# Later cache copies, earlier squares, and gate weight sums on VectorE in a four-layer trunk

**Profile.** How to read it: one execution, slowest core, us unless ns; L and a number is a source line. 1 busy time by engine, 2 the same in 40 slices (tenths; PEclk the granted TensorE clock), 3 DMA queues, 4 the chain that set the end, 5 groups by cost and what they waited for, 6 DMA issues and landing times.

```text
span 3135.2 us, 59256 instructions
## 1 busy us (share of the span) xinstructions
PE 3009.1 (96%) x22638; PEld 2802.1 (89%) x22638; DVE 1979.8 (63%) x3811; ACT 1202.0 (38%) x2650; POOL 716.8 (23%) x643
## 2 busy tenths in 40 slices
PE   9999999877999999997999999999999999999999
PEld 7877878756999999997898989888889999999999
DVE  6564736566777887777331313167667877787776
ACT  6343436634343433334122221345434443443432
POOL 0000001003444244443000000011112544324441
PEclk9999999978999999999999999999999999999999
DMA  6222256576323232222223132286763222232221
GB/s 231 94 95 90 80 178 186 149 266 256 138 94 108 82 108 94 106 95 86 87 86 115 58 130 96 99 275 203 232 196 116 108 94 107 92 122 98 98 103 67
DMA packets 162522, 400.83 MB, mean 128 GB/s; under 512 B 19792, under 2 KB 72176, under 8 KB 137960
## 3 DMA queue, kind: packets, MB, share of 16 engines
q1 hardware_dynamic: 134984, 200.20, 19.0%
q0 software_dynamic: 27360, 198.19, 17.9%
HBM read 324.37 MB, written 101.76 MB: 136 GB/s over the span
## 4 chain that ended last, share of the span: by engine, by line
PE 82%; DVE 5%; DMA 5%; ACT 2%; SPq 2%; issue 2%; POOL 1%; DVEq 0%; ACTq 0%; POOLq 0%
PE ps L1420 33%; PE ps L1660 25%; PE ps L1442 18%; DMA ret_s<-zS 2%; PE ps L1558 1%; PE ps L1690 1%; DMA raw<-in_w 1%; PE ps L1433 1%; DMA chunk<-g_cols 1%; PE ps L1519 1%; PE ps L1837 1%; PE ps L1537 1%; PE ps L1832 0%; DVE sc L2004 0%; ACT sc L1031 0%
## 5 line engine op out<-in xcount | busy, mean ns | idle before, releaser
L1420 PE MATMUL ps<-hidH,wHL 128*128 128x260 f32 (+1 forms) x2816 | 521.2, 283 | 22.0 <-DVE xT L2280 16.5
L1442 PE MATMUL ps<-wHL,hH 128*128 128x512 f32 x1664 | 525.7, 397 | 3.9 <-DVE qn L1974 2.5
L1420 PEld LDWEIGHTS ps<-hidH,wHL 128*128 128x128 f32 x2816 | 440.1, 189 | 24.2 <-DVE xT L2280 18.4
L1420 PE MATMUL ps<-hidL,wHL 128*128 128x256 f32 (+1 forms) x1408 | 396.9, 282 | 0.0
L1442 PEld LDWEIGHTS ps<-wHL,hH 128*128 128x128 f32 x1664 | 310.5, 188 | 84.2 <-issue 10.4
L1420 PE MATMUL ps<-hH,wHL 128*128 128x344 f32 x1536 | 368.5, 322 | 13.2 <-DVE hL L1890 11.3
L2280 DVE TENSOR_TENSOR xT<-ps,xT 128x260 f32<-128x260 f32 (+1 forms) x704 | 275.9, 419 | 88.3 <-PE ps L1420 85.7
L1442 PE MATMUL ps<-wHL,hL 128*128 128x512 f32 x832 | 329.5, 396 | 0.0
L1884 DVE TENSOR_TENSOR wHL<-raw,wHL 128x2048 fp32r<-128x2048 f32 x55 | 126.4, 2298 | 312.3 <-ACT wHL L932 312.1
L550 POOL DMA_DIRECT2D raw<-in_w x144 | 80.2, 557 | 939.0 <-DVE wHL L2217 340.5
L1420 PEld LDWEIGHTS ps<-hH,wHL 128*128 128x128 f32 x1536 | 267.5, 189 | 16.6 <-issue 12.1
(11 more groups left out here) (293 smaller groups left out, 5856.5 us busy)
## 6 DMA issues: line engine op xcount, KB each, us to landing
raw<-in_w POOLq DMA_DIRECT2D x188, 1024.0 KB, 5.1
qkv_rows<-ot SPq DMA_DIRECT2D x72, 256.0 KB, 2.0
zS<-in_state_in SPq DMA_DIRECT2D x32, 512.0 KB, 4.7
ret_s<-zS SPq DMA_DIRECT2D x32, 512.0 KB, 5.1
kv_s<-in_cache SPq DMA_DIRECT2D x2, 8160.0 KB
qkv<-qkv_rows SPq DMA_DIRECT2D x48, 256.0 KB, 4.3
g_cols<-rw SPq DMA_DIRECT2D x48, 172.0 KB, 2.4
v_rows<-rw SPq DMA_DIRECT2D x32, 256.0 KB, 2.1
```

Source lines behind the costliest of these rows:

```text
L1420: mm = pe.matmul(out, lhs[k][a], rhs[k][b], start=(k == 0 and q == 0), stop=(k == n - 1 and q == 2))
L1442: mm = pe.matmul(ps[:, b, :], x_[:, kc, c0:c0 + P], w_[:, s, kc % 4 * AW:(kc % 4 + 1) * AW], start=(kc == 0 and q == 0), stop=(kc == KC - ...
```

**Timings so far.**

| what | value |
|---|---|
| time, median of 3 runs | 3141.06 us (3131.3 to 3141.91) |
| the profiled execution | 3136.87 us, its span 3135.2 us |
| TensorE matmul busy | 3009.1 us (96%) |
| VectorE / ScalarE / GpSimd busy | 1979.8 (63%) / 1202.0 (38%) / 716.8 us (23%) |
| weight load raw<-in_w, 1024 KB, x188 | median 5.1 us from issue to landing |
| cache copies kv_s<-in_cache | two of 8160 KB, one of 4064 KB |
| DMA share, TensorE clock in 735 to 770 us | 0.64, 1.00 |
| DMA share, TensorE clock in 770 to 790 us | 0.94, 0.66 |
| TensorE busy in 770 to 790 us | 9.28 of 20 us |
| TensorE busy, clock in 2440 to 2460 us | 15.00 of 20 us, 0.91 |
| VectorE add of 128x512 f32 (line 2108) | 0.68 us |

**Computes.**

```python
def swiglu(h, w_gate, w_up, w_down):
    return (jax.nn.silu(h @ w_gate) * (h @ w_up)) @ w_down

for i in range(DEPTH):                      # DEPTH = 2
    hp, hs = rmsnorm(xp, mix_norm[i]), rmsnorm(xs, mix_norm[i])
    # i = 0: dilated window attention, new key/value rows; i = 1: retention
    ...
    xp, xs = xp + yp, xs + ys
    xp = xp + swiglu(rmsnorm(xp, ffn_norm[i]), f_w_gate[i], f_w_up[i], f_w_down[i])
    xs = xs + swiglu(rmsnorm(xs, ffn_norm[i]), f_w_gate[i], f_w_up[i], f_w_down[i])
# among the outputs: each sample cache, shifted by one row, with the new row at its end
new_bufs.append(cat[:, T:])
```

**Modification.** Four things move. The copies of the carried cache rows wait until turns 1, 4 and 7 of layer n = 1 have made their products, and the copies of new rows until turns 11, 12 and 13 have (the second half's first three). ScalarE makes the first four of the eight squares of layer n = 1's first half ahead of the last cut of the attention output. The buffers of squares and of their sum lie one tile further. In the first turn of each layer (h = 1), the four subtractions of the gate blocks for turn 1 go from GpSimd to VectorE, right after its token sums; there VectorE then makes two gated products ahead of the low cut of those sums, and spreads the low cuts of the token sums out between the others.

```diff
-    sq1 = aHF[:, 2, :].rearrange("p (b t) -> p b t", b=2)
-    acc1 = aHF[:, 3, :]
+    sq1 = aHF[:, 3, :].rearrange("p (b t) -> p b t", b=2)
+    acc1 = aHF[:, 4, :]
...
                 load(0, 1, r0 + 1, old)
-                pool.wait_ge(f_prod, at(PRODS, 7, 0, n0))
-                combinations(0, r0 + 1, n0 + 1, 0, True)
                 load(0, 0, r0 + 2, old)
...
             for g in range(G):
+                sp.wait_ge(f_prod, PRODS * (2 + 3 * g))
                 sp.dma_start(kv_s[g][:, 0:kv_s[g].shape[1] - 1, :], kv_cache[g][:, 1:, :]).then_inc(copied, 16)
 
             for g in range(G):
                 n = kv_p[g].shape[0]
+                sp.wait_ge(f_prod, PRODS * (12 + g))
...
-            act.wait_ge(b_out, 1)
-            act.activation(oH[:, :, 0:NS], ps[:, 7, 0:4 * NS].rearrange("p (c t) -> p c t", c=4), ACT.Copy).then_inc(o_hi, 1)
-
-            def f_squares(n, h, sq_, j0=None):
+            def f_squares(n, h, sq_, j0, ks):
...
+            f_squares(1, 1, sq1, J_WO, range(KC // 2))
+            act.wait_ge(b_out, 1)
+            act.activation(oH[:, :, 0:NS], ps[:, 7, 0:4 * NS].rearrange("p (c t) -> p c t", c=4), ACT.Copy).then_inc(o_hi, 1)
...
-                f_squares(n, 1, sq1, j0)
+                f_squares(n, 1, sq1, j0, range(KC // 2 if n == 1 else 0, KC))
...
+            def gate_sums(r0, n0):
+
+                b11, b21, b22, b12 = (raw[:, 0, b * BW:(b + 1) * BW] for b in range(4))
+                dve.wait_ge(f_prod, at(PRODS, 7, 0, n0))
+                dve.wait_ge(raw_loaded[0], at(16, 16, 1, r0))
+                tt(w_gate_f[:, 3, 1, :], b12, b11, ALU.subtract).then_inc(f_comb, 9)
+                tt(w_gate_f[:, 5, 1, :], b22, b12, ALU.subtract).then_inc(f_comb, 1)
+                dve.wait_ge(f_comb, at(8, 1, 1, n0))
+                tt(w_gate_f[:, 4, 1, :], b22, w_gate_f[:, 3, 1, :], ALU.subtract).then_inc(f_comb, 1)
+                dve.wait_ge(f_comb, at(8, 3, 1, n0))
+                tt(w_gate_f[:, 6, 1, :], b21, w_gate_f[:, 4, 1, :], ALU.subtract).then_inc(f_comb, 1)
+
             def plain_turn(n, h, r0, n0):
...
                 fourth_sum(n, h)
+                if h:
+                    gate_sums(r0, n0)
                 cut_plain(0, n0 + 1, 0)
-                cut_combined(0, r0 + 1, 0)
-                a_lo(n, h, 0)
-                a_lo(n, h, 1)
+                if not h:
+                    cut_combined(0, r0 + 1, 0)
+                    a_lo(n, h, 0)
+                    a_lo(n, h, 1)
                 plain_gated(h, n0, 0, 0)
                 plain_gated(h, n0, 0, 3)
+                if h:
+                    cut_combined(0, r0 + 1, 0)
+                    a_lo(n, h, 0)
                 hidden_lo(h, n0, 0, HIDDEN[0], 0, 0, 0)
                 hidden_lo(h, n0, 0, HIDDEN[1], 3, 1, 0)
                 plain_gated(h, n0, 0, 2)
                 plain_gated(h, n0, 0, 1)
+                if h:
+                    a_lo(n, h, 1)
```

More of the change, by code:

```diff
@@ L1085, in _ @@
             act.activation(oH[:, :, cols], ps[:, 6, :].rearrange("p (c t) -> p c t", c=4), ACT.Copy).then_inc(o_hi, 1)
-            act.wait_ge(b_out, 1)
-            act.activation(oH[:, :, 0:NS], ps[:, 7, 0:4 * NS].rearrange("p (c t) -> p c t", c=4), ACT.Copy).then_inc(o_hi, 1)
-            def f_squares(n, h, sq_, j0=None):
+            def f_squares(n, h, sq_, j0, ks):
                 before, cols, wide = squares_before(stat(n, h)), slice(HALF0[h], HALF0[h] + 2 * HALF_W[h]), 2 * HALF_W[h]
-                for k in range(KC):
-                    if j0 is not None:
-                        act.wait_ge(drained[(j0 + KC + k) % NB], drain(j0 + KC + k))
+                for k in ks:
+                    act.wait_ge(drained[(j0 + KC + k) % NB], drain(j0 + KC + k))
                     if k >= 2:
```

**Effect.** About level: a run takes 0.15% more time than it did.

The changed kernel took 3142.48 us (median of 20 runs, 3138.57 to 3148.02) against 3139.34 us for the kernel before (20 runs, 3131.3 to 3141.91): a ratio of 1.0015, 95% interval 1.0009 to 1.0022. It is slower by 0.15%. Nothing of the forecast gain arrived, yet the trace shows that most of it was made and then lost again.

A forecast was written before the change was run, and what follows sets the result against it. The prediction took TensorE to bound the kernel, idling only at a few joints. Gains of 7 + 14 + 4 + 4 = 29 us, less 1 us for the moved copies, gave 28 us: 3113 us, with 3101 to 3126 us 8 times in 10.

The forecast's parts named there:

- most slots are refilled some 20 us ahead of their use and only one or two loads meet each copy: Copies beside turns 2, 5 and 8: a load may take up to 24 us longer, yet only 1 us is taken off.
- The strongest way to the other side: Moved copies hold up the steady turns: three TensorE delays of 24.2 us add 73 us, 29 taken away, about 3185 us.
- Taking the copies away from the first turn, 14 us: Layer n = 1, sums of squares to turn 1's up products: 70.9 us against layer n = 3's 56.6, so 14 us go.
- The early squares, 7 us: Layer n = 1: four early squares start GpSimd some 6 us sooner; about 7 of TensorE's 7.4 us wait goes.
- The gate sums on VectorE, 4 us a layer: Start of turn 1, both layers: subtractions cost VectorE about 2.7 us but replace about 6 us of waiting; 4 us gained each.

**Why the prediction was wrong.**

The prediction was 3113 us, a gain of 28 us; the kernel came out slower by 0.15% (1.0009 to 1.0022). The main cause: the two 8160 KB cache copies, moved beside turns 5 and 8 of the first SwiGLU layer, held the 1 MB weight loads of those turns for 22.0 to 30.9 us in place of 5.1. The up load, which took 26.07 and 26.02 us, came too late for its use, and TensorE fell behind by 15.3 and 14.3 us. With the three copies left out the kernel took 3113.49 us, ratio 0.9923 (0.9907 to 0.994); with the same copies at the same places, but in runs of 2 KB, it took 3116.58 us, ratio 0.9933 (0.9917 to 0.995).

**The step that failed: "most slots are refilled some 20 us ahead of their use and only one or two loads meet each copy", and 1 us taken off for it.** All three loads of a turn met the copy. The margin of 20 us holds for the gate slot (19.5 us from issue to first use in a usual turn) and the down slot (26.8 us), not for the up slot: GpSimd issues that load behind the four gate subtractions, 9.2 us before its own first up subtraction of the next turn, and 5.1 us of that is the load itself. Some 4 us were spare, the load came 21 us late, and 17 of them reached GpSimd, which began the up subtractions 26.2 us after the issue. TensorE waited about 9 us for what hangs on them, and about 2 us for VectorE, which the late down load had held up; the rest of the 15 us I put down to matmuls at a lower clock (a granted 0.67 in the 20 us around the wait). The item measured 29 us, not 1. That is the whole gain that had been forecast.

The place of the load in GpSimd's program is part of the cause. VectorE's low cuts of the up block ended at 884.24 us, and the load was issued only at 889.23, after the gate subtractions. Issued ahead of them it would have had some 5 us more, an estimate from these two times; that order was not tried.

**The strongest way to the other side was named rightly, and priced too high.** It said that each of three copies would delay TensorE by the full 24.2 us, the slow load's 29.33 us less the usual 5.1, 73 us in all. Two did, by 15 us each, since part of the lateness was taken up on the way: of 21 us, 17 reached GpSimd and about 9 TensorE. The first copy, of half the size (4064 KB), cost nothing in TensorE's waits: it was issued at 773.09 us and its 4.16 MB had moved by 796 us, while the up load of that turn was issued only at 795.30, landed in 6.1 us, and the up subtractions waited there for TensorE.

**Taking the copies away from the first turn, 14 us: right in kind, somewhat high.** The 14 us were read as the difference of the two layers' first turns. With the copies moved and nothing else, the stretch from the sum of squares to turn 1's up products fell from 70.9 to 59.0 us, by 12 us; the same kernel was slower as a whole (3155.15 us, ratio 1.0054, 1.0037 to 1.007), because the two stalls outweigh it.

**The early squares, 7 us: right in size, but not all of it in the wait.** The forecast was that about 7 us of TensorE's 7.4 us wait for the sum of squares goes; 4.9 us of it went, down to 2.5 us. With the squares put back the kernel was at 1.0035 against 1.0015, which is 6.3 us (2 to 10 us by the intervals). What the wait leaves over comes from the clock, at least in part: in 700 to 716 us it was 0.72 to 0.78 in the traces with the long wait and 0.89 to 1.00 in those with the short one, and the 76 matmuls behind the wait took 14.9 us against 12.5 to 14.1.

**The gate sums on VectorE, 4 us a layer: right in kind, probably too high.** With them back on GpSimd the kernel was at 1.0030 against 1.0015, 4.7 us for the two layers together (0.6 to 8.9 us by the intervals); in the second SwiGLU layer the first turn became 1.8 us shorter (54.8 us from the sums of squares to turn 1's up products, 56.6 us before). The wait moved rather than vanished. The timeline of the second SwiGLU layer's turn 1 in the kernel after (start us, us, instruction, idle before and its releaser):

```profile
2440.75 1.92 ACT L1143 ACTIVATE w_gate<-w_gate_f 128x2048 fp32r<-128x2048 f32 x1 [2.23 <-DVE w_gate_f L2292]
...
2445.17 1.22 DVE L2193 TENSOR_TENSOR s4L<-s4F,aH 128x1024 fp32r<-128x1024 f32 x1
...
2448.14 1.28 POOL L569 TENSOR_TENSOR w_up_f<-raw 128x512 f32<-128x512 f32 x1 [2.06 <-PE ps L1690]
...
2448.50 4.24 DVE L2193 TENSOR_TENSOR aL<-aF,aH 128x1024 fp32r<-128x1024 f32 x2
...
2455.44 1.17 PE L1660 MATMUL ps<-aH,w_gate 128*128 128x256 f32 x8 [3.11 <-DVE u L2224]
```

ScalarE's cut of the gate sums waits 2.23 us where it waited 6.23, and TensorE no longer waits 4.77 us at turn 1's first product. But VectorE still has the low cuts of the token sums ahead of turn 1's first addition, and two of them take 4.24 us beside GpSimd's up subtractions, where one alone took 1.22. So TensorE stops 3.11 us at the fourth product instead. The kernel before has the like of it: the same instruction of VectorE took 2.28 us at 2443.91, beside GpSimd's up subtractions, and 1.21 us at 2451.19, when they were over.

**How badly a load meets a copy.** An up load took 5.1 us alone, 26.07 and 26.02 us beside copies in packets of 61 KB, and with those copies in packets of 2 KB the loads beside them took 7.4 to 8.8 us. The bytes copied are the same, and the DMA engines had room left: while the late up load was under way they were busy 0.63 of the time and moved 250 GB/s, where slices with weight loads alone show up to 437 (800 to 860 us of the kernel after).

The packet counts of the traces allow a comparison, as an estimate. A load is 144 packets (1152 for 8 loads), 9 to each of the 16 engines if they are spread evenly. A 61 KB packet of the copy kept its engine busy for 2.36 us (25.1% of 16 engines' 80 us, over 136 packets), a 2 KB packet for 0.085 us (27.2%, over 4096). A load beside the 61 KB packets took 16.9 to 25.8 us more than 5.1 us, which is 1.9 to 2.9 us for each of its nine packets on an engine, about what one packet of the copy took; beside the 2 KB packets it took 2.3 to 3.7 us more, 0.26 to 0.41 us for each of the nine, far less, but more than the 0.085 us of one packet of the copy. With the copies at their old place the slow load of the first turn took 29.33 us, and 29.66 us when the early squares let it be issued 4.8 us earlier beside the same backlog. That the packets' size is the cause remains a reading of these runs: in what order an engine took the packets of the two transfers was not shown, and the copy in 2 KB packets is also slower when it runs alone (about 205 against 261 GB/s), so its pace has a share that no run here separates.

**What to carry to other kernels.**

Before moving a background transfer into a steady loop, look up for each buffer of that loop when its load is issued and when it is first used, not a common margin: the buffer whose load is issued latest before its use decides, and here it had 4 us spare where 20 were assumed. Where one engine's program holds both the load and other work, the load can be late although its buffer is free: here VectorE's last cut of the up block ended at 884.24 us and GpSimd issued the load at 889.23. Ask also how the background transfer is cut, since here a load beside it was delayed far more when the packets of the transfer were large, at the same bytes (22.0 to 30.9 us in all beside packets of 61 KB, 7.4 to 8.8 beside packets of 2 KB); cutting a contiguous copy into runs of 2 KB was worth 26 us (ratio 1.0015 to 0.9933). And a gain at one joint is only measured at the end: keep the lead over the old kernel at several points of the chain, and the place where it goes shows at once.

**What the hardware showed unexpectedly.**

A contiguous DRAM-to-DRAM copy of 8160 KB went as 136 packets of 61 KB, and a 1 MB load beside it took 22.0 to 30.9 us instead of 5.1, with the DMA engines busy only 0.63 of the time. In 2 KB runs the same bytes cost such a load 2 to 4 us and the kernel about 3 us. The transfers themselves stayed large: each copy cut in two is still two transfers of 4080 KB or 2032 KB, and it was their packets that became small, 4096 of 2 KB in place of 136 of 61 KB for an 8160 KB copy.

With the copies at their old place the delay moved with the load of the first turn: issued at 737.53 us it took 29.33 us, issued at 732.74 us beside the same copies 29.66 us. The rest of the change is therefore not swallowed there: with the copies left at their old place the changed kernel took 3127.22 us, ratio 0.997 (0.9957 to 0.9982), which is faster than the kernel before and than the change as it was made.
